# Experts' weights asked for earlier, router products split by block, scan and beginning reordered, turns of y moved

### What does this kernel compute?

```python
for i in range(2):
    mod  = (silu(c) @ w_ada[i] + b_ada[i])          # likewise modc for the context
    hx   = rms_norm(x, norm1[i]) * (1 + mod[1]) + mod[0]
    p    = hx @ w_in[i]                             # q k v | z, xbc, dt | hyena
    y    = concat(rms(window_attention(q, k, v)), rms(ssd_scan(xbc, dt) * silu(z)),
                  group_rms(hyena(hy)))
    x    = x + mod[2] * (y @ w_out[i])
    h    = rms_norm(x, norm2[i]) * (1 + mod[4]) + mod[3]
    if i == 0:
        x = x + mod[5] * (silu(h @ wg) * (h @ wu)) @ wd            # 1024 x 2816
    else:
        top2 = top_k(h @ router, 2)
        x = x + mod[5] * sum_e(comb[:, e] * (silu(h @ wg[e]) * (h @ wu[e])) @ wd[e])
```

### What does the change do?

- Beginning: the raw features of `x` are transposed before the last modulation tile is in, half of them, and turned into features once the scale's half is known (`half_scale`); the filter products of stage 2 move behind the features. The modulation's first sums go through other buffers.
- Scan of the first layer: the hyena projections 3 and 4 stand before the scan's scores of blocks 2 and 3.
- Attention: `y_ready` is told right behind the scales, in the unit, and not at the unit's end; the hyena norm of the first layer's odd blocks and the two turns of y move one to two units back.
- Output and router of the second layer: block 0's features are turned inside the last output product, the router's products are one group for each block, into a buffer apart from HT; VectorE builds the first gather before it computes sizes and weights; the sum of an output product goes through another buffer.
- Experts' ring: chunk 0 uses the middle slot and its loads are issued as soon as y is told; those of chunks 1 and 2 follow by part, as the output tiles and x free the memory.

```diff
@@ -41,6 +41,7 @@
 MSLOTS = 3
+SLOT_OF = [1, 0, 2]
 MSLOT = 12288
@@ -168,6 +169,7 @@
         ht = HT.rearrange("p (k t) -> p k t", k=KD)
+        hx = GATE[:, 2 * D:4 * D].rearrange("p (k t) -> p k t", k=KD)
         gates = [GATE[:, :].rearrange("p (g s d) -> p g s d", g=2, s=2),
@@ -497,7 +499,7 @@
         HY_INV = [[(10, 11), (15, 16)], [(10, 11), (15, 16)]]
-        HY_NORM = [[17, 18], [16, 17]]
+        HY_NORM = [[17, 19], [16, 17]]
 
@@ -507,7 +509,7 @@
 
-        X_TURNS = {19: 0, 20: 1}
+        X_TURNS = {20: 0, 22: 1}
         X_QUARTERS = {21: (0, 0), 23: (0, 1), 24: (1, 0), 26: (1, 1), 27: (0, 2), 29: (0, 3), 30: (1, 2), 32: (1, 3)}
@@ -582,7 +584,7 @@
                 tile_ends(S)
-                home = 0 if t in FIRST_TILES else 2 if t in LATE_TILES else 4
+                home = 2 if t in LATE_TILES else 4
                 ada_open.append((layer, t, S.n, ada_no[0] % 2 + home))
@@ -607,12 +609,28 @@
                 filter_stage(0, 1)
+                ada_sums()
                 ada_products(0, 2)
                 ada_sums()
+                for b in range(2):
+                    c.hear(xn_ready)
+                    turn_half(b, 0, S)
+                ada_products(0, 3)
+                for b in range(2, NB):
+                    c.hear(xn_ready)
+                    turn_half(b, 0, S)
+                ada_sums()
+                for b in range(NB):
+                    turn_half(b, 1, V)
                 filter_stage(0, 2)
-                ada_products(0, 3)
-                ada_sums()
-                ada_sums()
+
+            def turn_half(b, half, r):
+
+                o = r.open()
+                for k in range(4):
+                    kk = 4 * half + k
+                    last = nc.tensor.transpose(o[:, k * P:k * P + P], xn[:, b, kk * P:kk * P + P], ident)
+                r.close(last)
 
@@ -701,17 +719,17 @@
                 ssd_grams(layer, 1)
-                ssd_scores(layer, 2)
                 w = tile(384)
...
                 tile_done.append(None)
+                ssd_scores(layer, 2)
                 ada_products(0, LATE_TILES[1])
...
                 ssd_grams(layer, 2)
+                hy_product(layer, w, 4)
                 ssd_scores(layer, 3)
-                hy_product(layer, w, 4)
                 ada_products(0, LATE_TILES[2])
@@ -944,6 +962,24 @@
 
+            def last_product(w):
+
+                pe.wait_ge(a_free, turned_y[1][0])
+                pe.wait_ge(v_free, turned_y[1][1])
+                lower, upper, o = S.open(), V.open(), V.open()
+                featured[0] = S.n, V.n - 1
+                for k in range(KD):
+                    if k == 6:
+                        c.hear(xn_ready)
+                        for r, turned_to, k0 in ((S, lower, 0), (V, upper, 4)):
+                            for q in range(4):
+                                lo = (k0 + q) * P
+                                last = nc.tensor.transpose(turned_to[:, q * P:q * P + P], xn[:, 0, lo:lo + P], ident)
+                            r.close(last)
+                    last = mm(o[:, :], ht[:, k, P:2 * P], w[:, k, :], start=k == 0, stop=k == KD - 1)
+                V.close(last)
+                tile_ends(V)
+
             def output(layer):
@@ -977,24 +1013,29 @@
                 product(w1, 0)
-                product(w1, 1)
-                to_features(xn, [0, 1], xn_ready)
+                last_product(w1)
+                logits(0)
+                to_features(xn, [1], xn_ready)
+                featured[1] = S.n, V.n
+                logits(1)
+
+            featured = {}
+
+            def logits(b):
+                pe.wait_ge(router_in, 16)
+                pe.wait_ge(a_free, featured[b][0])
+                pe.wait_ge(v_free, featured[b][1])
+                o = V.open()
+                V.close(over_k(o[:, 0:NE], lambda k: hx[:, k, b * P:b * P + P], lambda k: router[:, k, :]))
 
             def route():
-                pe.wait_ge(router_in, 16)
-                o = V.open()
-                for b in range(2):
-                    last = over_k(o[:, b * NE:b * NE + NE], lambda k: ht[:, k, b * P:b * P + P],
-                                  lambda k: router[:, k, :])
-                V.close(last)
                 for b in range(2):
...
                             last = nc.tensor.transpose(o[:, k * P:k * P + P],
-                                                       ht[:, 4 * half + k, b * P:b * P + P], ident)
+                                                       hx[:, 4 * half + k, b * P:b * P + P], ident)
                         S.close(last)
-                marks["h_turned"] = S.n
                 c.hear(sel_ready)
...
@@ -1338,8 +1378,8 @@
 
-                sp.wait_ge(*tile_done[own[-1][0]])
                 if layer == 0:
+                    sp.wait_ge(*tile_done[own[-1][0]])
                     ffn_loads(0, range(2, STEPS), *ffn)
@@ -1349,26 +1389,22 @@
                     def rows_loads(j, s, half, wg, wu):
-                        i, lo, n, k0 = s % MSLOTS, CHUNK * s, MWIDTH[s], 4 * half
+                        i, lo, n, k0 = SLOT_OF[s % MSLOTS], CHUNK * s, MWIDTH[s], 4 * half
                         if j > 0 or s >= MSLOTS:
...
                                 sp.wait_ge(gu_full, FFN_TILES + n_used)
-                        elif s == 2 and half == 1:
-                            sp.wait_ge(a_free, marks["h_turned"])
                         for x, w in enumerate((wg, wu)):
...
                     def down_loads(j, s, wd):
-                        i, lo, n = s % MSLOTS, CHUNK * s, MWIDTH[s]
+                        i, lo, n = SLOT_OF[s % MSLOTS], CHUNK * s, MWIDTH[s]
                         if j > 0 or s >= MSLOTS:
                             sp.wait_ge(down_used, j * MSTEPS + (s - MSLOTS + 1))
-                        elif s == 1:
-                            sp.wait_ge(x_ready, NB + 2)
                         sp.dma_start(mdn[i][:, 0:n // P, :], wd[lo:lo + n, :].rearrange("(f p) d -> p f d", p=P)
@@ -1378,10 +1414,23 @@
                         wg, wu, wd = [rows_of(w, at) for w in ("moe_w_gate", "moe_w_up", "moe_w_down")]
-                        for s in range(MSTEPS):
+                        if e == 0:
+                            rows_loads(0, 0, 0, wg, wu)
+                            rows_loads(0, 0, 1, wg, wu)
+                            down_loads(0, 0, wd)
+                            sp.wait_ge(*tile_done[own[-2][0]])
+                            rows_loads(0, 1, 0, wg, wu)
+                            down_loads(0, 1, wd)
+                            rows_loads(0, 2, 0, wg, wu)
+                            sp.wait_ge(*tile_done[own[-1][0]])
+                            rows_loads(0, 1, 1, wg, wu)
+                            rows_loads(0, 2, 1, wg, wu)
+                            sp.wait_ge(x_ready, NB + 2)
+                            down_loads(0, 2, wd)
+                        for s in range(MSLOTS if e == 0 else 0, MSTEPS):
                             rows_loads(e, s, 0, wg, wu)
                             rows_loads(e, s, 1, wg, wu)
-                            if s:
+                            if s > MSLOTS or e and s:
                                 down_loads(e, s - 1, wd)
@@ -1466,15 +1515,16 @@
 
-            def features(layer, blocks, wh):
+            def features(layer, blocks, wh, told=False):
                 coef = coefs[layer]
                 for b in blocks:
-                    if b == 0 or (layer == 1 and b == 2):
+                    if not told and (b == 0 or (layer == 1 and b == 2)):
                         c.hear(coef_ready)
...
                     for k in range(4):
-                        last = f(ht[:, k, b * P:b * P + P], o[:, k * P:k * P + P], ACT.Identity,
+                        last = f((hx if (layer, wh) == (1, 2) else ht)[:, k, b * P:b * P + P],
+                                 o[:, k * P:k * P + P], ACT.Identity,
                                  scale=coef[:, wh + 1, k, s:s + 1], bias=coef[:, wh, k, s:s + 1])
@@ -1683,13 +1733,15 @@
                     filter_stage(0)
-                    take_ada(0)
-                    take_ada(0)
+                    take_ada(4)
+                    take_ada(4)
                     filter_stage(1)
                     squares(0, range(NB), True)
-                    take_ada(0)
-                    take_ada(0)
-                    features(0, range(NB), 0)
+                    take_ada(4)
+                    c.hear(coef_ready)
+                    features(0, [0, 1], 0, told=True)
+                    take_ada(4)
+                    features(0, [2, 3], 0, told=True)
                 else:
@@ -1712,8 +1764,9 @@
                     squares(layer, [0], False)
+                    features(layer, [0], 2)
                     squares(layer, [1], False)
-                    features(layer, [0, 1], 2)
+                    features(layer, [1], 2)
                 if layer == DEPTH - 1:
@@ -1812,6 +1865,18 @@
 
+            def half_scale(half):
+
```

(80 more changed lines are left out.)

### What did one profiled run look like?

How to read it: one execution, slowest core, us unless ns; L and a number is a source line. 1 busy time by engine, 2 the same in 40 slices (tenths; PEclk the granted TensorE clock), 3 DMA queues, 4 the chain that set the end, 5 groups by cost and what they waited for, 6 DMA issues and landing times.

```text
span 1903.8 us, 21751 instructions
## 1 busy us (share of the span) xinstructions
PE 1791.8 (94%) x9206; PEld 998.0 (52%) x9206; DVE 551.0 (29%) x1367; ACT 257.3 (14%) x592; POOL 32.9 (2%) x44
## 2 busy tenths in 40 slices
PE   5999799788999999999999978999999989998997
PEld 2454454564777777777656555444434333443442
DVE  2206566553332244210223862222010110101012
ACT  1221133222000000000022321101101000110010
POOL 0001000000000000000010000000000000000000
PEclk7999889899999999999999788899999989999999
DMA  9221242133755578553302013999999999999997
GB/s 335 106 77 62 104 177 88 45 105 117 236 200 198 166 263 298 202 177 100 122 34 78 1 43 126 394 388 394 390 393 388 387 394 390 393 386 393 387 394 262
DMA packets 227089, 437.46 MB, mean 230 GB/s; under 512 B 9640, under 2 KB 79656, under 8 KB 226856
## 3 DMA queue, kind: packets, MB, share of 16 engines
q1 hardware_dynamic: 226984, 435.99, 63.3%
HBM read 434.92 MB, written 1.05 MB: 229 GB/s over the span
## 4 chain that ended last, share of the span: by engine, by line
PE 73%; SPq 16%; DVE 5%; DMA 3%; issue 2%; ACT 1%; POOL 0%; POOLq 0%; DVEq 0%; ACTq 0%
PE bank L1147 16%; SPq L1362 13%; PE bank L546 12%; PE bank L1160 8%; PE bank L1035 7%; PE bank L1091 4%; PE bank L1042 3%; PE bank L643 3%; SPq L1372 3%; DMA mem<-in_moe_w_down 2%; PE bank L821 2%; PE bank L1098 2%; PE bank L661 2%; PE bank L844 1%; PE bank L582 1%
## 5 line engine op out<-in xcount | busy, mean ns | idle before, releaser
L1035 PE MATMUL bank<-mem,X 128*64 128x512 f32 (+1 forms) x1536 | 318.9, 562 | 0.7 <-ACT X L1452 0.7
L1147 PE MATMUL bank<-mem 128*128 128x256 f32 x1408 | 313.2, 381 | 1.5 <-ACT mem L1452 1.5
L1147 PEld LDWEIGHTS bank<-mem 128*128 128x128 f32 x1408 | 267.6, 191 | 50.8 <-issue 14.4
L546 PE MATMUL bank<-mem 128*128 128x512 f32 (+1 forms) x608 | 225.1, 528 | 3.1 <-ACT mem L1452 2.9
L1452 ACT ACTIVATE mem<-bank 128x512 f32<-128x512 f32 (+3 forms) x208 | 97.1, 481 | 750.8 <-PE bank L1147 446.6
L1035 PEld LDWEIGHTS bank<-mem,X 128*64 128x64 f32 x1536 | 104.5, 137 | 178.8 <-issue 170.4
L546 PEld LDWEIGHTS bank<-mem 128*128 128x128 f32 x608 | 116.5, 195 | 102.8 <-issue 94.3
L1757 DVE TENSOR_TENSOR GATE<-GATE,bank 128x256 f32<-128x256 f32 (+1 forms) x72 | 23.9, 359 | 483.0 <-ACT GATE L1452 483.0
L1160 PE MATMUL bank<-mem 128*128 128x512 f32 x352 | 158.1, 592 | 0.0
L1091 PE MATMUL bank<-mem,GATE 128*64 128x512 f32 x640 | 144.6, 594 | 1.0 <-DMA mem<-in_moe_w_down 1.0
L1452 ACT ACTIVATE GATE<-bank 128x256 f32<-128x256 f32 (+2 forms) x120 | 41.3, 372 | 534.4 <-PE bank L1035 372.7
(11 more groups left out here) (231 smaller groups left out, 1404.6 us busy)
## 6 DMA issues: line engine op xcount, KB each, us to landing
mem<-in_moe_w_gate SPq DMA_DIRECT2D x80, 1024.0 KB, 15.1
mem<-in_moe_w_up SPq DMA_DIRECT2D x80, 1024.0 KB, 14.8
mem<-in_moe_w_down SPq DMA_DIRECT2D x40, 2048.0 KB, 16.6
mem<-in_w_ada SPq DMA_DIRECT2D x24, 1024.0 KB, 5.9
mem<-in_w_ada SPq DMA_DIRECT2D x10, 2048.0 KB, 8.1
mem<-in_ffn_w_gate SPq DMA_DIRECT2D x20, 1024.0 KB, 5.5
mem<-in_ffn_w_up SPq DMA_DIRECT2D x20, 1024.0 KB, 8.1
mem<-in_ffn_w_down SPq DMA_DIRECT2D x20, 1024.0 KB, 10.0
```

Of the source, the lines that this page charges most:

```text
L546: last = mm(o, lhsT(k), rhs(k), start=(k == 0), stop=(k == KD - 1))
L1035: last = mm(o[64 * h:64 * h + 64, 0:n], xe[:, k, 0:64], gu[:, k, :, n // 2 * h:n // 2 * h + n // 2], start=k == 0, stop=k == KD - 1)
L1147: last = mm(TILE_BANKS[n % 3][:, 256 * w:256 * w + 256], gu[:, k, w, f * P:f * P + P], ht[:, k, 256 * J:256 * J + 256], k == 0, k == KD - 1)
```

### How fast was the old version?

| what | us |
|---|---|
| median of 3 runs | 1903.09 |
| lowest, highest | 1900.08, 1904.02 |
| profiled execution, its own time | 1905.59 |
| its span in the trace | 1903.8 |

### What was predicted before the run?

TensorE, with waits for VectorE, was taken to bound the first layer, and expert weight transfers (708 us) the second. Terms 12 + 5 + 1 + 3.5 + 4 = 25.5 us, all on the path, gave 1878 us, range 1867 to 1889.

### Faster or slower?

The kernel now needs 0.87% less time.

| what | before | changed |
|---|---|---|
| first comparison, median us (7 runs each) | 1904.02 | 1884.53 |
| lowest to highest | 1900.08 to 1904.71 | 1880.93 to 1894.16 |
| second comparison, on another occasion (11 and 6 runs) | 1904.95 | 1889.83 |
| lowest to highest | 1900.24 to 1908.68 | 1880.16 to 1891.23 |
| profiled execution, its own time / span | 1905.59 / 1903.8 | 1884.53 / 1882.7 |

The ratio to the kernel before is 0.9913 in both, with intervals of 0.9887 to 0.9938 and 0.9893 to 0.9933: the change makes the kernel faster by 0.9%. By the medians it is 19.5 us in the first comparison and 15.1 us in the second.

A forecast was written before the change was run, and what follows sets the result against it.

The forecast's parts named there:

- the scan's term: First layer's scan: projections placed first fill TensorE's 6.76 and 3.97 us waits and part of what precedes them; about 12 us.
- the turns of y: First layer's attention: TensorE waits 10.4 us in two waits for y; turning one or two units later gains 5 us.
- the beginning: Kernel's start: features still wait for the last modulation tile, and the filter products move behind them; 1 us.
- the hand-over: Before the first expert: half the router products move behind block 1's normalisation, four small VectorE operations leave the path; 3.5 us.
- the early loads: Experts' ring: first loads leave about 30 us sooner, but three slots fill and stand; 4 us counted.
- every term as lying on the path: Whole kernel: the gains of all five terms, 25.5 us together, shorten the path.
- The forecast's rival: Second layer: early expert loads take bandwidth from the last output tile, later y turns cost a unit each; about 1908 us, slower 0.02.

### Why was the prediction right, and where it was not?

The prediction was 1878 us, 25.5 us faster, within 1867 to 1889. Measured were 19.5 us in the first comparison (1884.53 us) and 15.1 us in a second one (1889.83 us, just above the range). The sign was right; the size was too large. That the first figure lies in the range is in part luck: the scan's term was 4.4 us too small, and the turns of y, the beginning, the hand-over and the early loads were together some 12 us too large.

**The main cause is the scan's order in the first layer.** With two hyena projections placed before the scan's scores of blocks 2 and 3, and nothing else changed, the kernel took 1884.52 us against 1903.17 us. With all of the change but this, it took 1905.05 us against the same 1903.17 us. The stretch of the scan took 63.01 and 63.36 us in the two traces with the old order and 46.57 to 46.59 us in the six with the new one.

- **The scan, forecast at 12 us, gave 16.4 us.** The mechanism was right: TensorE stood 6.76 and 3.97 us waiting for VectorE's work, with projections behind it that need nothing of VectorE, and these now fill the waits. Idle time fell from 12.50 to 0.85 us. The term was too small because it counted idle time alone: the granted clock rose from 0.86, a mean of stretches at 1.2 and at 2.4 GHz, to 1.00, which is 2.4 GHz throughout, so the same matmuls took 45.73 us in place of 50.51 us. Eight small products took 2.07 us right behind a wait of 6.76 us, and 1.16 us in the changed kernel, where TensorE had been idle for only 0.84 us. The Trainium skill, "TensorE: Matmul & The Clock Gate", section "Part 1: The HAM clock gate", says that the clock has two levels, 1.2 and 2.4 GHz, set by how busy TensorE has been; the rows agree: the projection that followed these small products took 8.59 us, and 7.13 us where TensorE came to it from work.

- **The turns of y, forecast at 5 us, gave nothing.** This step failed. It took a wait that is seen at one instruction for time that can be won. With the turns one to two units later the 7.9 us wait at the turn went and a second one of 2.5 us stayed, but a wait of 4.2 us appeared at the first quarter of the output product, and the attention's transposes waited 3.5 us where they had waited 0.8 us. Idle time in the attention, up to the second quarter of the output product, was 12.85 us before and 11.97 us after; with the turns put back in the changed kernel it was 11.54 us, and that kernel took 1882.01 us, against 1884.53 and 1889.83 us of the changed one. VectorE has the same 79.9 us of work in the stretch in all three.

- **The beginning, forecast at 1 us, gave nothing and rather cost 2 us.** In the first pair of traces the first large projections started at 52.00 us in place of 54.15 us. That is no gain of the change: with the old beginning they started at 51.70 and 54.15 us in two traces, with the new one at 50.89 to 54.32 us in six. From there to the scan TensorE is busy without a gap, and this took 123.9 us in both traces with the old beginning and 125.6 to 126.6 us in the six with the new one. Between 48 and 60 us the granted clock was 1.00 in the two, and 0.57 to 0.62 in five of the six (0.86 in the other): the low stretch had stood ahead of the large matmuls and now falls on them.

- **The hand-over, from the second turn of y in the second layer to the first expert, was forecast at 3.5 us and was worth about 1 us at an equal clock.** The router's products on the path went from 6.97 to 3.55 us as forecast, but TensorE's idle time only fell from 7.75 to 6.48 us. The stretch took 59.16 us before, at a granted clock of 0.77 of full speed. In the five traces with the new hand-over and the router's weights loaded early it took 58.2 to 58.3 us at 0.78 in three, and 56.02 and 53.45 us at 0.82 and 0.85 in the others, all with the same idle time. So the 3.1 us of the first pair of traces are for the most part the clock.

- **The early expert loads, forecast at 4 us, were worth 0.3 to 1.1 us against the kernel before.** The mechanism was right, the size was not. The forecast said that the three slots of the ring fill and then stand, and they did. From the first expert's start to the last down products it is 683.88 us before and 683.63 and 682.82 us after (to the end of the kernel 702.39 us before, 703.84 and 701.57 us after), though the first load leaves 55.6 us ahead in place of 28.8 us. Three slots hold 18.9 MB, which is 48 us of transfers; the sync engine then stood 21.9 us until TensorE freed a half slot, and during the first expert the transfers ran at 314 GB/s in place of 391. When the second expert began, both kernels had moved the same: before, 134.52 us at 385 GB/s, 51.8 MB; after, 161.37 us at 323 GB/s, 52.1 MB. The loads are of use in one way only. With the shorter hand-over and the experts' loads held as before, the first load leaves 26.0 us ahead and the experts take 3.4 us longer than with the early loads. In all four traces with a late start it is 712.3 to 713.7 us from the first load to the last down products, close to the 708 us that 276.8 MB take at 391 GB/s. The transfers set the time there, and a shorter hand-over only takes lead away. The Trainium skill, "DMA: Bandwidth & Descriptors", section "Anatomy of one DMA — SWDGE (gpsimd) path", says that DMA engines do not wait on semaphores and that every such wait is on the issuing sequencer. The trace agrees, here with loads that the sync engine issues: the 48.1 us in six waits for a freed half slot stand at the sync engine.

- **The experts do not hide what the first mixer gains.** The prediction took every term as lying on the path, though the transfers of the experts run without a break. That was right: their start moves with what is ahead of them. With the scan's order alone changed, the first load was asked for at 1149.78 us in place of 1172.64 us, and the experts behind it took the same 683.8 us.

The forecast's rival, that early loads would delay the last output tile, did not happen: TensorE had no wait for a load between the second turn of y and the first expert.

What stays open: how much of the difference between the changed kernel's own runs, 1880.16 to 1894.16 us, lies in the parts of the change. It goes with the clock and not with idle time: in two traces of the same kernel the second mixer took 146.88 us at 0.93 and 151.17 us at 0.89. What decides in a run which clock it gets was not found. Nor were the beginning and the hand-over run alone.

### What carries over to other kernels?

Before moving a consumer of another engine's result, look for work behind it that does not need that engine, and put this work into the wait; where TensorE waits, the gain can be more than the idle time, as the clock came back with it here (11.65 us of idle time and 4.78 us of clock). A wait at one instruction is worth moving only if the total idle time of its stretch falls, which is read by subtracting busy time from length in both traces. Earlier loads into a ring help only until the consumer sets the pace: here 28.8 us ahead were nearly enough, and 55.6 us gave 0.3 to 1.1 us more. A stretch that runs faster in one pair of traces is to be looked at in every other trace that has the same code there, before it is counted as a gain.

### What was not expected of the hardware?

In stretches of equal work and nearly equal idle time the length followed the granted clock: 97.19 us at 0.95 and 93.79 us at 0.98 with 9.87 us of idle time each; over the attention of three kernels, with 12.85, 11.97 and 11.54 us of idle time, 114.90, 118.65 and 121.65 us of busy time at 0.91, 0.88 and 0.86; and over the same hand-over, in five traces with 6.48 us of idle time each, 53.45 us at 0.85, 56.02 us at 0.82 and 58.2 us at 0.78. Differences of 3 to 5 us between two traces of this kernel are within what the clock alone does, and a part of a change that is worth less is not to be read from one span.
